# Tile 1's choice handed to the gathers as heads 1, 2, 2 and 3 instead of 2, 2, 2 and 2

**Trace summary.** How to read it: one execution, slowest core, us unless ns; L and a number is a source line. 1 busy time by engine, 2 the same in 40 slices (tenths; PEclk the granted TensorE clock), 3 DMA queues, 4 the chain that set the end, 5 groups by cost and what they waited for, 6 DMA issues and landing times.

```text
span 2534.5 us, 29421 instructions
## 1 busy us (share of the span) xinstructions
PE 2215.9 (87%) x10898; PEld 1543.6 (61%) x10898; DVE 1490.4 (59%) x3475; ACT 638.8 (25%) x1802; POOL 1018.6 (40%) x1028
## 2 busy tenths in 40 slices
PE   9999999999999998797886556387789899999998
PEld 7999876666666987685431344132366455546595
DVE  3442179898998649856455677510166738775210
ACT  6662234455554221001100100110122000001320
POOL 0000014555665304545566555655534627661000
PEclk9999999999999999898999767689988899999999
DMA  6667567999998979999999899979988979998374
GB/s 241 220 208 247 212 234 280 383 373 361 362 367 307 374 279 359 408 409 382 358 409 363 312 357 371 410 287 349 406 317 324 411 285 403 412 412 324 130 306 167
DMA packets 191839, 831.37 MB, mean 328 GB/s; under 512 B 21440, under 2 KB 21696, under 8 KB 159952
## 3 DMA queue, kind: packets, MB, share of 16 engines
q0 software_dynamic: 147456, 536.94, 55.1%
q1 hardware_dynamic: 43664, 290.46, 30.5%
q10 hardware_dynamic: 576, 2.10, 0.2%
HBM read 827.31 MB, written 2.10 MB: 327 GB/s over the span
## 4 chain that ended last, share of the span: by engine, by line
PE 61%; DVE 19%; issue 7%; DMA 5%; ACT 3%; POOL 3%; another core or an unknown queue 2%; DVEq 0%; ACTq 0%
PE ps L1117 60%; DVE rows L2503 9%; DMA rows<-in_pv,eidxT 3%; POOL rows L1089 3%; DVE arena L2125 1%; DMA wr<-in_wgate 1%; DVE h L2527 1%; DVE ps L2527 1%; DMA rows<-in_pu,eidx 0%; ACT arena L1605 0%; DVE rows L2039 0%; DVE rows L2125 0%; DVE arena L2186 0%; DVE rows L2037 0%
## 5 line engine op out<-in xcount | busy, mean ns | idle before, releaser
L1089 POOL DMA_INDIRECT rows<-in_pu,eidx x512 | 484.8, 947 | 912.8 <-DVE arena L2125 364.6
L1117 PE MATMUL ps<-arena,wr 128*128 128x128 f32 (+4 forms) x3968 | 773.3, 353 | 34.8 <-issue 17.3
L1117 PEld LDWEIGHTS ps<-arena,wr 128*128 128x128 f32 x3968 | 603.2, 194 | 185.8 <-issue 47.2
L2503 DVE CUSTOM_DVE_ANT_0 rows<-rows,ps 128x1024 f32<-128x1024 f32 x512 | 594.0, 1216 | 6.1 <-issue 4.5
L1117 PE MATMUL ps<-hT,wr 128*128 128x128 f32 (+2 forms) x1600 | 373.5, 391 | 52.1 <-issue 49.6
L1089 POOL DMA_INDIRECT rows<-in_pv,eidx x256 | 289.3, 1130 | 189.6 <-DVE h L2527 112.2
L1117 PEld LDWEIGHTS ps<-hT,wr 128*128 128x128 f32 x1600 | 263.2, 200 | 158.3 <-issue 69.6
L1089 POOL DMA_INDIRECT rows<-in_pv,eidxT x256 | 244.4, 955 | 169.9 <-PE ps L1117 66.9
L1117 PE MATMUL ps<-rows,wz 128*32 128x512 f32 x1024 | 212.6, 628 | 55.8 <-DMA rows<-in_pv,eidxT 35.2
L1117 PE MATMUL ps<-wr,arena 128*128 128x256 f32 (+2 forms) x704 | 182.1, 414 | 0.0
L2527 DVE SCALAR_TENSOR_TENSOR h<-rows,wgt,h 128x1024 f32<-128x1024 f32 x132 | 168.9, 1280 | 5.2 <-DMA rows<-in_pv,eidx 3.7
(11 more groups left out here) (369 smaller groups left out, 2282.9 us busy)
## 6 DMA issues: line engine op xcount, KB each, us to landing
wr<-in_wg SPq DMA_DIRECT2D x48, 1024.0 KB
wr<-in_wgu SPq DMA_DIRECT2D x33, 1024.0 KB
wr<-in_wgate SPq DMA_DIRECT2D x24, 1024.0 KB
wr<-in_wso SPq DMA_DIRECT2D x24, 1024.0 KB
wr<-in_wq SPq DMA_DIRECT2D x16, 1152.0 KB
wr<-in_wsc SPq DMA_DIRECT2D x16, 1024.0 KB
wr<-in_wqku SPq DMA_DIRECT2D x15, 1024.0 KB
wr<-in_wdn SPq DMA_DIRECT2D x14, 1024.0 KB
```

What stands on the lines that cost most here:

```text
L1089: e.indirect_dma_start(ring[slot_of[i]], None, A[table], bass.IndirectOffsetOnAxis(ap=index[:, t, k:k + 1], axis=0)).then_inc(gathered[slo ...
L1117: return e.matmul(o, l, r, start=start, stop=stop, skip_group_check=True)
L2503: e.tensor_tensor_reduce(row, row, wide[:], 1.0, 0.0, MUL, ADD, dots[:, k:k + 1]).then_inc(*dve.up(*u))
```

**Starting point.**

- median of 3 runs: 2531.53 us (2528.7 to 2535.73)
- profiled execution, its own time: 2536.26 us
- its span in the profile: 2534.5 us
- mean granted PE clock: 0.935
- PE busy: 2215.9 us (87%)
- DVE busy: 1490.4 us (59%)
- POOL busy: 1018.6 us (40%)
- DMA moved: 831.37 MB, mean 328 GB/s
- gathers' queue, share of 16 engines: 55.1%
- chain that ended last: PE 61%, DVE 19%, issue 7%, DMA 5%

**Reference program.**

```python
q = (xb @ w_q).reshape(PEER_BLOCK, PEER_HEADS, 2, PEER_HALF)
s = jnp.einsum('thjd,hjkd->thjk', q, sub_keys)
sv, si = lax.top_k(s, PEER_TOPK)
cand = sv[:, :, 0, :, None] + sv[:, :, 1, None, :]
cs, ci = lax.top_k(cand.reshape(PEER_BLOCK, PEER_HEADS, 256), PEER_TOPK)
i1 = jnp.take_along_axis(si[:, :, 0], ci // PEER_TOPK, axis=-1)
i2 = jnp.take_along_axis(si[:, :, 1], ci % PEER_TOPK, axis=-1)
eidx = i1 * PEER_N_KEYS + i2
g = jax.nn.softmax(cs, axis=-1)
act = jax.nn.gelu(jnp.einsum('td,thkd->thk', xb, expert_u[eidx]), approximate=False)
return jnp.einsum('thk,thkd->td', g * act, expert_v[eidx])
```

**Change tried.** The even cut of the heads into `PIECES` becomes a table of edges. Groups 0 and 2 keep their pieces (4+4 heads, and 8 heads); tile 1 goes from 2+2+2+2 to 1+2+2+3. The rest of the diff makes each place that used the even cut read the table.

```diff
-PIECES = (2, 4, 1)
+EDGES = ((0, 4, 8), (0, 1, 3, 5, 8), (0, 8))
...
     def decode(t, piece):
-        pl.add("slots", q, t, piece, v=1.0 + 1.4 / PIECES[q])
+        pl.add("slots", q, t, piece, v=1.0 + 0.175 * heads_in(q, piece))
...
-                pl.add("sub", q, t, j, part, piece, v=vc(2048 // PIECES[q]))
+                pl.add("sub", q, t, j, part, piece, v=vc(256 * heads_in(q, piece)))
...
     def decoded(t, h):
-        n = 8 // PIECES[q]
-        if h and h % n == 0:
-            yield from decode(t, h // n - 1)
+        if h in EDGES[q][1:-1]:
+            yield from decode(t, EDGES[q].index(h) - 1)
...
-        if q == 1 and h and h % (8 // PIECES[1]) == 0:
+        if q == 1 and h in EDGES[1][1:-1]:
             pl.add("toplast", q, t0, h, v=1.5)
             yield from decoded(t0, h)
...
 def piece_of(kind, t, k):
 
-    return k * pieces_of(t) // 128 if kind == "dot" else pieces_of(t) - 1
+    edges = edges_of(t)
+    return sum(16 * x <= k for x in edges) - 1 if kind == "dot" else len(edges) - 2
...
         for k in range(128):
-            if k and k * pieces_of(t) % 128 == 0:
-                yield ("chosen", t, k * pieces_of(t) // 128)
+            if k and k % 16 == 0 and k // 16 in edges_of(t):
+                yield ("chosen", t, edges_of(t).index(k // 16))
...
-                    if h and (kind == "toplast" or q != 1 or h % (8 // PIECES[1])):
+                    if h and (kind == "toplast" or q != 1 or h not in EDGES[1]):
```

More of the change, by code:

```diff
@@ L422, in decode @@
             for part in range(2):
-                pl.add("sub", q, t, j, part, piece, v=vc(2048 // PIECES[q]))
+                pl.add("sub", q, t, j, part, piece, v=vc(256 * heads_in(q, piece)))
                 yield True
-        pl.add("chosen", q, t, piece, v=0.3 if piece < PIECES[q] - 1 else 1.2)
+        pl.add("chosen", q, t, piece, v=0.3 if EDGES[q][piece + 1] < 8 else 1.2)
         yield True
@@ L463, in plan_choose @@
         pl.add("toplast", q, t, 8, v=1.5)
-        yield from decode(t, PIECES[q] - 1)
+        yield from decode(t, len(EDGES[q]) - 2)
 def plan_attend(pl, A, t0, t1):
@@ L635, in plan_out, with heads_in, edges_of @@
     yield True
-def pieces_of(t):
-    return next(PIECES[q] for q, (a, b) in enumerate(GROUPS) if a <= t < b)
+def heads_in(q, piece):
+    return EDGES[q][piece + 1] - EDGES[q][piece]
+def edges_of(t):
+    return next(EDGES[q] for q, (a, b) in enumerate(GROUPS) if a <= t < b)
 def piece_of(kind, t, k):
-    return k * pieces_of(t) // 128 if kind == "dot" else pieces_of(t) - 1
+    edges = edges_of(t)
+    return sum(16 * x <= k for x in edges) - 1 if kind == "dot" else len(edges) - 2
 def plan_experts(pl):
@@ L869, in choose_parts @@
             first = [("u2T", [128, 8, 128 * nt])] + [(f"q_sb{i}", [128, 2, 128 * nt]) for i in range(2)]
-            h_ = 8 // min(PIECES[0:2]) if nt == 1 else 8 // PIECES[2]
+            h_ = max(heads_in(q, i) for q in ((0, 1) if nt == 1 else (2,)) for i in range(len(EDGES[q]) - 1))
             small = [(f"cx{i}", [128, h_, 16]) for i in range(3)] + [(f"cy{i}", [128, h_, 16]) for i in range(4)]
@@ L1029, in build @@
         consumers = ("dot", "vrow", "rows")
-        narrow = NR0 + sum(2 if u[0] == "rows" else 1 for u in pl.units[:pl.units.index(("chosen", 1, 1, PIECES[1] - 1))]
+        narrow = NR0 + sum(2 if u[0] == "rows" else 1 for u in pl.units[:pl.units.index(("chosen", 1, 1, len(EDGES[1]) - 2))]
                            if u[0] in consumers)
@@ L1108, in gpsimd @@
                         before_of[issued] <= used if before_of[issued] is not None else
-                        slot_of[issued] < NR0 or (1, PIECES[1] - 1) in chosen):
+                        slot_of[issued] < NR0 or (1, len(EDGES[1]) - 2) in chosen):
                     gather(issued)
@@ L1813, in scalar @@
                                  ACT.Copy).then_inc(*act.up("score", q, h))
-                elif kind == "chosen" and u[3] == PIECES[u[1]] - 1:
+                elif kind == "chosen" and EDGES[u[1]][u[3] + 1] == 8:
                     _, q, t, piece = u
@@ L2024, in heads_of @@
             def heads_of(q, piece):
-                n = 8 // PIECES[q]
-                return slice(n * piece, n * piece + n)
+                return slice(EDGES[q][piece], EDGES[q][piece + 1])
             def top16(parts):
@@ L2290, in vector @@
                     e.tensor_tensor(first, first, last, ADD).then_inc(*dve.up())
-                    if piece == PIECES[q] - 1:
+                    if EDGES[q][piece + 1] == 8:
                         e.tensor_reduce(rd[:], m["cv"][:, i], AX.X, ALU.max).then_inc(*dve.up())
```

**Forecast.** DMA was taken as the scarce thing where the change acts; spare DMA time of some 2.5 us, up to 7 if dots move too, was priced at 4 us off, giving 2527.5 us, range 2517 to 2538.

**Effect.** New time over old: 1.0041, so close to no change.

The kernel became slower: 2541.0 us (median of 29 runs, 2530.86 to 2552.24) against 2530.56 us (29 runs, 2520.15 to 2537.23), a ratio of 1.0041 with a 95% interval of 1.003 to 1.0051. The profiled execution took 2541.39 us, with a span of 2539.6 us against 2534.5, and the same 29421 instructions and 831.37 MB of DMA. Lines of the file have moved by four or five: L1117 is now L1122, L1089 is L1094, L2503 is L2507, L2329 is L2333.

A forecast was written before the change was run, and what follows sets the result against it.

The forecast's parts named there:

- The first piece, 7 us earlier: Tile 1's start: head 0's sums (2.1 us) and one-head decode (3.5 us) follow at once; first gather near 948.5, about 7 us earlier.
- DMA is the scarce thing where the change acts: Around tile 1's first gather: DMA busy 0.68 at 230 GB/s before it, 1.01 at 383 GB/s from it on.
- The value of the early piece: Tile 1's first gathers: 8 move forward, filling some 2.5 us of spare DMA time, up to 7 with dots; 4 us taken.
- spare DMA time of 2.5 us: Before tile 1's first gather: DMA time the 8 earlier gathers can fill, about 0.32 of 7 us, some 2.5 us.
- up to 7 if the dots move too: Tile 1's start: if the planned dots move forward with the first piece, the gain is up to the full 7 us.
- the 4 us taken off: Whole kernel: the gain settled on for the earlier first piece, 4 us off the time.
- The last piece, of three heads, hardly moves the wider ring: End of tile 1's choice: the last piece ends where all searching ends, so the wider ring hardly moves.
- The way to a slower kernel that I named: Earlier gathers take bandwidth from query and gate weights, worse dot/search order; PE's 2.5 us loss three or four times, about 2540 us; slower 0.18.

**Why the prediction was wrong.**

I predicted 2527.5 us (2517 to 2538) and called faster likelier than slower. The kernel took 2541.0 us, 0.41% more.

**The first piece, 7 us earlier.** Right, and its parts too: head 0's sums took 2.1 us and the decode of one head 3.7, for 2.1 and 3.5 estimated. The first gather went out 8.5 us behind the start of the first search, for 15.5 us in before.

**DMA is the scarce thing where the change acts.** Right, and more so than I used it. From the first search to tile 1's first row of `expert_v` both kernels move 102.1 MB; before took 266.3 us, after 277.2 us. What left DMA idle in that stretch was paid for by its end.

**The value of the early piece: spare DMA time of 2.5 us, up to 7 if the dots move too; minus 4 us taken.** This is the step that failed, in two ways. First, the spare DMA time (0.32 of 7 us, which is 2.2 and not 2.5) was filled, but the gain did not last: after eight gathers the ring was full, POOL waited 9.8 us for the first dot, which had moved forward by only 2.8 us (4.1 counted from the first search), and 30.6 us behind the start of the first search 8.8 MB had been moved, for 9.4 in before. Second, the step took the rest of the stretch as unchanged, at no cost, and that is where the loss was made; the 4 us taken off became 10.4 us added. The plan around the piece changed: the merges of the mixer's output slices 2, 3 and 4 now stand behind 299, 306 and 314 rows instead of 297, 304 and 312, and DVE reached the merge of slice 3 later than PE its product. Some 110 us on, that decided how long POOL could issue gathers without a break.

**The last piece, of three heads, hardly moves the wider ring.** Wrong in size. The last row numbers of tile 1 came at 1047.66 instead of 1040.61; counted from the first search, 106.2 us for 100.4, so 5.8 us later. Nor does the last piece's size explain most of it: with the last piece alone at three heads (2, 2, 1, 3) that time is 101.9 us, so 1.5 us later. It was not the cause of the loss: this same kernel has a ratio of 1.0002 (0.9984 to 1.0019), while the early first piece with a last piece of two heads (1, 2, 3, 2) costs 1.0033 (1.0014 to 1.0052).

**The way to a slower kernel that I named** was a worse order, with PE short of weights, about 2540 us. The order was part of it, the means was not (in the stall the profile shows no wait for a load of weights), and that the size came out right was luck.

**The main cause.** The earlier first piece shifted the plan so that one train of gathers grew from 19 to 26, and PE stalled behind it for 16 us instead of 5.3. At the end of tile 1's choice the ring widens from 8 to 13 buffers, and POOL issues gathers back to back, one each 1.24 us. Some 16 to 19 us into such a train PE slows to a matmul each 1.4 to 2.8 us, with no wait that the profile shows, until the gathers run out. In before DVE ran into a merge that PE had not finished, waited 8.8 us, and so ended the train after 19 gathers: 5.3 us of PE idle time. In after that merge was ready, DVE did eight more dots, the train had 26 gathers and PE idled 16 us. DVE then waited 19.0 us for PE, POOL 16.4 us for DVE, and 11 us more of DMA time than in before went unused. That it is the train was shown by making it longer in the kernel before: with that merge moved eight dots back, and nothing of the choice changed, PE's idle time went from 5.3 to 16.2 us and the kernel was 1.0051 (1.0032 to 1.0071) of before. Breaking the train of after in one place only moved the stall 30 us on, and the time stayed at 1.0036 (1.0019 to 1.0052). With every gather of that stretch tied to PE's progress the stalls were gone in both kernels and so was the gap (1.0054 for after, 1.0072 for before), though the pacing itself costs more than it saves, by waits that could hide part of a gap.

**What stays open** is why PE creeps in a long train. Its instructions then come 0.7 to 1.4 us apart, loads of weights and matmuls alike. A long train is not enough by itself: from 2229.01 to 2250.68 us of before 18 gathers were issued without a break at 411 GB/s, and PE, with matmuls of 512 columns, was busy all the time. The Trainium skill, Runtime: NRT & Kernel Launch, section Instruction fetch mechanics, says that an engine's instructions are streamed in by DMA in blocks of 16 KiB while it works. The traces agree on the size (16384 bytes on the queue named next); the idea that a full DMA queue holds such a block back is mine. The trace of after does not settle it: between 1040 and 1095 us it has one such block, on a queue that carries 86 of them in the whole run (the trace does not name the engine); it started at 1056.67 and took 1.1 us, as its neighbours do in both kernels (0.9 to 1.1 us), and the next one comes at 1105.81, when PE has long gone on. Bandwidth alone does not do it: at 1044 to 1060 us of before the DMA engines moved 410 GB/s as well, and PE ran on. Nor is the slowness PE's alone: around the last of the first eight gathers DVE, in a chain of short instructions, waited 0.4 to 1.0 us for its own instruction before, five times between 957 and 962 us of after and four times between 964 and 968 us of before. And "issue" only says that the profile found no releaser; the pause of 9.62 us that the one added wait made on POOL carries that label too.

**What to carry to other kernels.**

In a stretch that moves a fixed number of bytes at full rate, judge a reordering by the DMA time that it leaves unused to the end of the stretch, and not by the hole that it fills at its start. An engine's wait can be useful: here DVE's 8.8 us at a merge was what kept the gathers from running far ahead of PE, and filling that wait with work made the kernel 0.5% slower. Where a fixed plan interleaves two streams, a change of one stream's first piece moves every later meeting point; count, in the plan, how much of one stream stands before each meeting with the other before you price the change.

**What the runs showed of the hardware.**

PE can slow to a crawl with no wait that the profile shows, while gathers of 512 KB are issued back to back. The same picture, single matmuls with gaps of up to 2.3 us between them, comes back later in both kernels: from 1449 us of before the gaps add up to 13.3 us, from 1459 us of after to 14.1 us, each about 13 to 15 us into a train of 23 gathers. The granted clock falls with the stall. In after it was 1.00 (2.4 GHz) for 1060 to 1065 us, as PE began to falter, 0.50 (1.2 GHz) for 1070 to 1085 us, and 1.00 again from 1090 us on, with PE at work without a pause since 1084.24.
